# A decoder layer with eight of twelve modulation chunks computed during linear attention and the gates' products computed during softmax attention

### What does this kernel compute?

```python
cond = jax.nn.silu(c)
mod = cond @ ada_w[l] + ada_b[l]                      # (1, 1024) @ (1024, 6 * 1024)
shift1, scale1, gate1, shift2, scale2, gate2 = jnp.split(mod, 6, axis=-1)
h = rms_norm(x, norm_mix_w) * (1 + scale1) + shift1
c_q, c_kv, k_rope, slab, gate_a, gate_b = split(h @ w_in)
o_a = mla_branch(c_q, c_kv, k_rope, ...)              # softmax attention, 8 heads, 512 tokens
o_b = rwkv7_branch(slab, ...)                         # linear attention (delta rule)
merged = sigmoid(gate_a) * o_a + sigmoid(gate_b) * o_b
x = x + gate1 * (merged @ w_out)
h = rms_norm(x, norm_ffn_w) * (1 + scale2) + shift2
x = x + gate2 * moe_ffn(h, ...)                       # top 4 of 32 experts
```

### What was edited?

Four of the twelve modulation chunks stay in adaLN, the fourth in a buffer of its own. The other eight are loaded in halves of 1 MB during linear attention, where VectorE multiplies them by the conditioning vector and adds them up, 64 operations placed after its additions; the eight sums over 128 partitions go to HBM and come back in softmax attention, where TensorE adds up the partitions with eight matmuls and a row of ones, and the modulation rows are stored from there. The gates' 16 tiles are computed as plain fp32 products in softmax attention: four between the tiles of its preparation, twelve in thirds of eight matmuls between its 32 steps, all through bank 7, and the ring's chunks are put in that order. The output block applies the sigmoid to the stored tiles and multiplies them onto the branches' products. Cut to its core:

```diff
+def ada_chunk(a, j, lo=0, hi=D):
+
+    return a["ada_w"][0, lo:hi, 512 * j:512 * j + 512].rearrange("(k p) n -> p k n", p=P)
+
...
-    chunks = [rows(a["ada_w"], 512 * j, 512 * j + 512) for j in range(12)]
+    chunks = [ada_chunk(a, j) for j in range(RING)]
     chunks += [rows(a["w_in"], slab + 3 * WIDTH, slab + SLAB)]
     chunks += [rows(a["w_in"], slab + 512 * j, slab + 512 * j + 512) for j in range(3)]
     chunks += [rows(a["w_in"], 0, MLA_IN)]
+    chunks += [rows(a["w_in"], GATES + 512 * j, GATES + 512 * j + 512) for j in range(4)]
     chunks += [rows(a["w_o_mla"], 0, D), rows(a["rwkv_w_o"], 0, D)]
-    chunks += [rows(a["w_in"], GATES + 512 * j, GATES + 512 * j + 512) for j in range(4)]
     chunks += [rows(a["w_out"], 512 * j, 512 * j + 512) for j in range(2)]
     return chunks
...
-ADA0, LO, RKV, MLA, OA, OB, GA, GB, WOUT, N_CHUNKS = 0, 12, 13, 16, 17, 18, 19, 21, 23, 25
+ADA0, LO, RKV, MLA, GATE, OA, OB, WOUT, N_CHUNKS = 0, 3, 4, 7, 8, 12, 13, 14, 16
...
+LATE = 8
...
-            for i in range(RING, 12 + RING):
-                j = i - RING
-                sp.wait_ge(*pe.at(f"k{j}"))
-                sp.wait_ge(*vec.at(f"a{j}_{KD - 1}"))
-                load_chunk(g, sp, i)
...
+            sp.dma_start(g.ada_last[:, :, :], ada_chunk(a, 3)).then_inc(last_in, 16)
+            for i in range(RING):
+                sp.wait_ge(*pe.at(f"k{i}"))
+                sp.wait_ge(*vec.at(f"a{i}_{KD - 1}"))
+                load_chunk(g, sp, i + RING)
...
-            for j in range(12):
+            def modulation(j):
                 sc.wait_ge(*pe.at(f"p{j}"))
-                dst = g.mod1[:, j, :] if j < 4 else g.mod[:, (j - 4) // 2, (j % 2) * 512:(j % 2) * 512 + 512]
-                sc.copy(dst, ps[1 + j % 3][:, :]).then_inc(*act(f"mod{j}"))
-                if j == 1:
-                    sc.wait_ge(*vec.at("rstd"))
-                    for t in range(NT):
-                        sc.activation(g.xn[:, t, :], g.x[:, t, :], ACT.Copy, scale=g.rstd[:, t:t + 1]).then_inc(*act(f"xn{t}"))
+                sc.copy(g.mod1[:, j, :], ps[1 + j % 3][:, :]).then_inc(*act(f"mod{j}"))
+
+            modulation(0)
+            modulation(1)
+            sc.wait_ge(*vec.at("rstd"))
+            for t in range(NT):
+                sc.activation(g.xn[:, t, :], g.x[:, t, :], ACT.Copy, scale=g.rstd[:, t:t + 1]).then_inc(*act(f"xn{t}"))
+            modulation(2)
+            modulation(3)
+            sc.wait_ge(*vec.at("gain"))
+            for k in ks[1::2]:
+                sc.wait_ge(*pe.at(f"h{k}"))
+                sc.activation(g.hT[:, k, :], ps[bank_of[k]][:, :], ACT.Identity, bias=g.mod1_cols[:, k:k + 1], scale=g.gain[:, k:k + 1]).then_inc(*act(f"h{k}"))
...
-
...
-            for j in range(12):
-                accumulate(j)
...
-                if j == 5:
-                    for q in range(4):
-                        columns(q)
-                    ve.wait_ge(*vec.at("mcol3"))
...
-                    ve.wait_ge(*vec.at("gain"))
-                if j in (6, 7):
-                    for k in range(4 * (j - 6), 4 * (j - 6) + 4):
-                        feature(k)
...
+
+            ve.wait_ge(g.small_in, 16 * 9)
+            ve.wait_ge(*pe.at("mcol"))
+            ve.tensor_copy(g.mod1_cols[:, :], ps[0][:, 0:2 * KD]).then_inc(*vec("mcol"))
+            ve.wait_ge(*vec.at("mcol"))
+            at = ROWS["norm_mix_w"][0]
+            ve.scalar_tensor_tensor(g.gain[:, :], g.mod1_cols[:, KD:2 * KD], 1.0, g.cols[:, at:at + KD], ALU.add, ALU.mult).then_inc(*vec("gain"))
+            ve.wait_ge(*vec.at("gain"))
+            for k in ks[0::2]:
+                ve.wait_ge(*pe.at(f"h{k}"))
+                ve.tensor_scalar(g.hT[:, k, :], ps[bank_of[k]][:, :], g.gain[:, k:k + 1], g.mod1_cols[:, k:k + 1],
+                                 ALU.mult, ALU.add).then_inc(*vec(f"h{k}"))
...
-            for j in range(12):
-
-                te.wait_ge(*chunk_loaded(g, j))
+            def modulation(j):
+                te.wait_ge(*loaded(j))
...
+                    mm = te.matmul(out, g.rep[:, k, :], weights(j)[:, k, :], start=(k == 0), stop=False)
...
-                if j == 4:
-
-                    for q in range(4):
-                        te.wait_ge(*act.at(f"mod{q}"))
-                        for b in range(4):
-                            mm = te.transpose(ps[4 + q][:, 128 * b:128 * b + 128], g.mod1[:, q, 128 * b:128 * b + 128], g.ident[:, :])
-                        mm.then_inc(*pe(f"mcol{q}"))
-                if j == 5:
-                    te.wait_ge(*act.at(f"xn{NT - 1}"))
...
-                        mm.then_inc(*pe(f"h{k}"))
+
+            def features(k):
+                for t in range(NT):
+                    mm = te.transpose(ps[bank_of[k]][:, P * t:P * t + P], g.xn[:, t, P * k:P * k + P], g.ident[:, :])
+                mm.then_inc(*pe(f"h{k}"))
+
+            for j in range(3):
+                modulation(j)
+            te.wait_ge(*act.at(f"xn{NT - 1}"))
+            for k in range(5):
+                features(k)
+            te.wait_ge(*act.at("mod2"))
+            features(5)
+            modulation(3)
+
+            te.wait_ge(*act.at("mod3"))
+            for i in range(2 * KD):
+                mm = te.matmul(ps[0][:, i:i + 1], g.mod1[0:1, i // 4, P * (i % 4):P * (i % 4) + P], g.ones[0:1, 0:1], start=True, stop=True)
+            mm.then_inc(*pe("mcol"))
+            te.wait_ge(*vec.at("h0"))
+            features(6)
+            te.wait_ge(*act.at("h1"))
+            features(7)
...
-            ve.wait_ge(g.mod_out, 16)
...
+        staged = g.mod[:, :, :].rearrange("p (b k) (a n) -> p b (k a) n", b=2, n=512)
+        bias_rows = (g.w_lo, g.w_g)
+        late_in, bias_in = ([g.sem(ctx, f"{n}{i}") for i in pair] for n in ("late_in", "late_bias_in"))
+        late_ops = [f"ad{j}{k}" for j in range(LATE) for k in range(KD)]
+        spots = [f"gm{f}11" for f in fts for _ in range(2)] + [f"t{f}{l}" for l in range(1, 5) for f in fts for _ in range(2)]
+        spots += [f"tt{f}5" for f in fts for _ in range(3)] + [f"r{f}1" for f in fts for _ in range(3)]
+        late_at = {}
+        for n, spot in zip(late_ops, spots, strict=True):
+            late_at.setdefault(spot, []).append(n)
...
+        vec_names = ["zero0", "zero1"] + [x for n in vec_names for x in [n] + late_at.get(n, [])] + ["s_first"]
...
+        @block.sync
+        def _(sp):
+            def bias(j):
+                sp.dma_start(bias_rows[j % 2][0:1, :], g.a["ada_b"][:, 512 * (j + 4):512 * (j + 4) + 512]).then_inc(bias_in[j % 2], 16)
+
+            def part(j):
+                sp.wait_ge(*vec.at(f"ad{j}{KD - 1}"))
+                sp.dma_start(g.mod_parts[j], g.square[:, j % 2, :]).then_inc(g.parts_out[j % 2], 16)
+
+            sp.wait_ge(*vec.at("zero1"))
+            for j in range(LATE):
+                if j >= 2:
+                    sp.wait_ge(*vec.at(f"ad{j - 2}0"))
+                bias(j)
+                for h in pair:
+                    if j:
+                        sp.wait_ge(*vec.at(f"ad{j - 1}{4 * h + 3}"))
+                    sp.dma_start(staged[:, h], ada_chunk(g.a, j + 4, 512 * h, 512 * h + 512)).then_inc(late_in[h], 16)
+                    if h and j:
+                        part(j - 1)
+            part(LATE - 1)
...
+            for i in pair:
+                sc.wait_ge(g.parts_out[i], 16 * LATE // 2)
...
+            def late(spot):
+
+                for n in late_at.get(spot, []):
+                    j, k = int(n[2]), int(n[3])
+                    acc, before = g.square[:, j % 2, :], bias_rows[j % 2][:, :]
+                    if k % 4 == 0:
+                        ve.wait_ge(late_in[k // 4], 16 * (j + 1))
+                    if k:
+                        ve.wait_ge(*vec.at(f"ad{j}{k - 1}"))
+                        before = acc
+                    else:
+                        ve.wait_ge(bias_in[j % 2], 16 * (j // 2 + 1))
+                        if j >= 2:
+                            ve.wait_ge(g.parts_out[j % 2], 16 * (j // 2))
+                    ve.scalar_tensor_tensor(acc, staged[:, k // 4, k % 4, :], g.cond[:, k:k + 1], before, ALU.mult, ALU.add).then_inc(*vec(n))
+
+            for i in pair:
+                ve.memset(bias_rows[i][:, :], 0.0).then_inc(*vec(f"zero{i}"))
...
+                    late(f"gm{f}{r}1")
...
+                    late(f"t{f}{l}" if l < 5 else f"tt{f}{l}")
...
+                late(f"r{f}1")
...
+        (g.qkT, g.qk, g.rope, g.v_tok, g.probT, g.o_tok, g.ss2, g.ssn, g.stat, g.trig, g.ang, g.turns,
+         g.posf, g.junk2) = g.sb(ctx, qkT=([P, 2, HEADS, SEQ], F32), qk=([P, 2, 2 * HEADS, QK], F32), rope=([P, 4, 2 * HEADS, HALF], F32),
...
+        qkT = [g.qkT[0:QK, i] for i in range(2)]
+        low, high = (buf[:, :, :].rearrange("p a n -> p (a n)") for buf in (g.x, g.mod))
+        w_q, w_kv = low[:, 0:1536].rearrange("p (k n) -> p k n", k=2), low[:, 1536:2560]
```

(182 more changed lines are left out.)

150 lines of the change are left out of this document (40 added, 110 removed).

### Where does the old version spend its time?

One profiled execution on the slowest core, in us unless ns is written; L12 is line 12 of the kernel. 1 busy time (PEld: TensorE's weight loads), 2 busy tenths in 40 slices (PEclk: granted clock), 3 DMA queues, 4 the chain that ended last, 5 costly groups with the idle time before them and its releaser, 6 DMA issues.

```text
span 1950.8 us, 30583 instructions
## 1 busy us (share of the span) xinstructions
PE 1826.6 (94%) x11056; PEld 1412.6 (72%) x11056; DVE 1420.5 (73%) x1609; ACT 1090.2 (56%) x1175; POOL 338.5 (17%) x248
## 2 busy tenths in 40 slices
PE   5999999659999956999999999999999999999998
PEld 2444699348478854888888888888888888888884
DVE  3516733545234546999999999999999999999994
ACT  2013322345312123777777777777777777777771
POOL 3000240120000001122131221221312212212220
PEclk9999999769999966999999999999999999999998
DMA  9920000400131216999999999999999999999995
GB/s 349 346 78 0 2 4 4 157 0 1 43 130 44 87 57 241 381 368 366 368 371 368 367 365 373 367 370 364 369 368 368 369 372 368 371 368 369 370 361 238
DMA packets 247409, 500.39 MB, mean 256 GB/s; under 512 B 14730, under 2 KB 16839, under 8 KB 246131
## 3 DMA queue, kind: packets, MB, share of 16 engines
q1 hardware_dynamic: 235108, 480.87, 67.9%
q0 software_dynamic: 9648, 17.32, 2.4%
q10 hardware_dynamic: 2592, 1.31, 0.3%
HBM read 495.76 MB, written 21.51 MB: 265 GB/s over the span
## 4 chain that ended last, share of the span: by engine, by line
PE 61%; DVE 0%; ACT 0%; ACTq 0%; issue 0%
PE bank L1798 18%; PE bank L1796 18%; PE bank L1797 18%; PE bank L1793 2%; PE bank L1811 1%; PE bank L1783 1%; PE bank L1874 1%; PE bank L1868 1%; DVE sb_e_lo L1994 0%; ACT sb_e_hi L1880 0%; DVE sb_mod L2082 0%; DVE sb_mod L2085 0%; DVE sb_x L2087 0%; ACTq L1729 0%; DVE sb_x_lo L1991 0%; ACT sb_y L1890 0%
## 5 line engine op out<-in xcount | busy, mean ns | idle before, releaser
L1994 DVE TENSOR_TENSOR sb_e_lo<-sb_w_raw,sb_e_hi 128x2048 fp32r<-128x2048 f32 x388 | 875.6, 2284 | 1.8 <-ACT sb_e_hi L1880 1.8
L1880 ACT CAST sb_e_hi<-sb_w_raw 128x2048 fp32r<-128x2048 f32 x389 | 742.6, 1909 | 82.0 <-PE bank L1798 49.0
L1796 PE MATMUL bank<-sb_e_hi,sb_x_hi 128*128 128x512 f32 x1032 | 409.7, 397 | 0.0
L1798 PE MATMUL bank<-sb_e_hi,sb_x_lo 128*128 128x512 f32 x1032 | 404.4, 392 | 0.0
L1797 PE MATMUL bank<-sb_e_lo,sb_x_hi 128*128 128x512 f32 x1032 | 403.5, 391 | 0.0
L1965 POOL TENSOR_TENSOR sb_tick<-sb_ones 128x1 f32<-128x1 f32 x64 | 171.5, 2680 | 872.4 <-DVE sb_row L2063 697.0
L1798 PEld LDWEIGHTS bank<-sb_e_hi,sb_x_lo 128*128 128x128 f32 x1032 | 194.3, 188 | 42.6
L1797 PEld LDWEIGHTS bank<-sb_e_lo,sb_x_hi 128*128 128x128 f32 x1032 | 194.6, 189 | 40.3
L1796 PEld LDWEIGHTS bank<-sb_e_hi,sb_x_hi 128*128 128x128 f32 x1032 | 194.7, 189 | 36.6
L1796 PE MATMUL bank<-sb_e_hi,sb_a_hi 128*128 128x512 f32 x512 | 205.5, 401 | 0.0
L1798 PE MATMUL bank<-sb_e_hi,sb_a_lo 128*128 128x512 f32 x512 | 200.3, 391 | 0.0
(11 more groups left out here) (398 smaller groups left out, 2504.3 us busy)
## 6 DMA issues: line engine op xcount, KB each, us to landing
sb_w_raw<-in_w_gate_up_dram SPq DMA_DIRECT2D x262, 1024.0 KB, 6.8
sb_w_raw<-in_w_down_dram SPq DMA_DIRECT2D x128, 1024.0 KB, 7.4
sb_ring<-in_ada_w_dram SPq DMA_DIRECT2D x12, 2048.0 KB, 11.0
sb_ring<-in_w_in_dram SPq DMA_DIRECT2D x7, 2048.0 KB, 10.0
sb_x<-in_x_dram SPq DMA_DIRECT2D x2, 2048.0 KB, 13.5
sb_ring<-in_w_out_dram SPq DMA_DIRECT2D x2, 2048.0 KB, 7.9
sb_e_hi<-y_rows SPq DMA_DIRECT2D x4, 1024.0 KB, 8.4
sb_e_lo<-y_rows SPq DMA_DIRECT2D x4, 1024.0 KB, 15.6
```

The source lines that it names most:

```text
L1796: te.matmul(out, hi[:, k0 + k, :], w_hi, start=(first and k == 0 and what >= 2 * GU), stop=False)
L1798: mm = te.matmul(out, lo[:, k0 + k, :], w_hi, start=False, stop=(last and k == 3))
L1880: return sc.copy(g.e_hi[:, p % PARTS, :, :], raw(p))
L1994: return ve.tensor_tensor(g.e_lo[:, p % PARTS, :, :], raw(p), g.e_hi[:, p % PARTS, :, :].bitcast(F32), ALU.subtract).then_inc(split_done[p ...
```

### How fast was the old version?

| what | value |
| --- | --- |
| time, median of 3 runs | 1952.88 us (1952.4 to 1953.12) |
| the profiled execution: its time | 1952.62 us |
| the profiled execution: its span | 1950.8 us |
| TensorE (PE) busy | 1826.6 us, 94% |
| VectorE (DVE) busy | 1420.5 us, 73% |
| ScalarE (ACT) busy | 1090.2 us, 56% |
| GpSimd (POOL) busy | 338.5 us, 17% |

### What did the forecast say?

The prediction took TensorE to bound the kernel where the change acts, except adaLN, paced by weight chunks from HBM. Its terms, -39 + 8 + 10 - 3, summed to -24 us: 1930 us, from 1915 to 1944.

### Faster or slower?

Change in run time: +1.1%.

The kernel became slower: 1974.93 us (1969.97 to 1976.43, 7 runs) against 1952.64 us for the kernel before (8 runs), a ratio of 1.011 with a 95% interval of 1.0097 to 1.0122. The profiled execution took 1975.23 us with a span of 1973.5 us, 22.7 us more than before.

The account below looks back on a forecast made before the run.

Parts of the forecast that it names:

- 39 us gone: AdaLN, ahead of the projection: with four of twelve chunks left, the projection starts near 50 us instead of 89.53 us.
- Mostly fit into the gaps: Linear attention: VectorE's sixty-four more operations, about 38 us, mostly fit into its gaps; longer chain and load waits cost +8 us.
- The prediction's own way to a loss: Linear attention: late loads don't keep up, VectorE holds TensorE's steps some 50 us, time about 1970 us; chance of slower 0.04.
- +10 us for the late sums ahead of the query products: Before softmax attention's first products: eight 512-column matmuls, two records of 0.43 us each, and their copies cost +10 us.
- +4 us for four gate tiles in the preparation: Softmax attention's preparation: four tiles, 28 us, go where TensorE waits 20.7 us for VectorE's rotary output, costing about +4 us.
- +80 us for twelve gate tiles in the softmax steps: Softmax steps: twelve tiles, 83 us, hardly hide as TensorE is already busy; about +80 us with waits for the single bank.
- -85 us and most of a wait of 5.5 us in the output: Output block: loses the gates' 85 us and most of the 5.5 us wait for the merged halves.
- The gates' sum of -3 us: Softmax attention and output together: moving the gates, as plain fp32 instead of split in three, is worth about -3 us.

### Why was the prediction wrong?

The prediction was 1930 us, 1915 to 1944, faster; the measured time is 1974.93 us. The main cause of the outcome is that each half of the change puts its work where TensorE sets the pace and gets back less than that costs. With the gates moved alone the kernel was 18.2 us slower: 110 us of matmuls that went mostly into steps where TensorE had no room, and a bank taken from the transposes, against 94 us saved in the output block. With the late modulation parts alone it was 4.7 us slower (ratio 1.0004 to 1.0029): 32 us saved ahead of the projection, and 30 us lost in linear attention, 5 us in the preparation of queries and keys and 2 us in the projection.

Step by step, with differences between the traces of the kernels before and after unless another kernel is named:

- **"39 us gone" in adaLN**, which loses eight of its twelve chunks, came out as 34.3 us. The order of events was right; the columns and features after the fourth chunk took until 55.2 us and not 50. The projection gave 2.7 us of that back, since its first 10 us ran at a mean granted clock of 0.72, where it had been 1.00, after TensorE had been busy for 5.8 of 8.3 us.
- **"Mostly fit into the gaps", +8 us, for VectorE's 64 late operations in linear attention** is a step that failed: +29.8 us. It priced VectorE's busy share, and its waits for the loads, and nothing else. About half of the loss is the operations themselves: with 14 of the 16 loads left out and all operations kept, linear attention was 14.0 us longer than before. Of these, 6.6 us lie ahead of the levels, the rounds of matmuls and additions that make up its middle part. The first operations stand there between VectorE's multiplications with the masks, beside GpSimd, and two of them took 2.41 us; TensorE waited 7.7 us for the masks, where it had waited 1.1 us. In the levels it is 7.6 us: VectorE's idle time lay in pieces of 0.58 us between pairs of additions that TensorE's next level needs, and in one of 4.3 us after each level, and two operations of 1.53 us together went behind each pair. The operations were also longer than the 0.6 us that the prediction took: 56 of them took 0.87 us on average. The other half was not in the prediction at all: while 1 MB loads ran, TensorE stopped for 13.5 us in the middle of groups of matmuls without a wait; with 14 of the 16 loads gone these stops were 0.2 us, and with all loads and a quarter of the operations 10.3 us, linear attention being 15.8 us longer than before. The prediction's own way to a loss, VectorE standing in front of loads that don't keep up, came to only 3.3 us.
- **+10 us for the late sums ahead of the query products**: the preparation grew by 4.9 us in the kernel with the late parts alone. This term was too large.
- **+4 us for four gate tiles in the preparation** failed most after that: with the gates moved alone it grew by 22.8 us. The tiles are 64 records at 0.43 us, 27.5 us. The idle time was used, since TensorE's wait of 20.7 us for VectorE's rotary output fell to 1.4 us, but the prediction did not look at what the gates' bank was taken from. Three banks for four groups of transposes made TensorE wait 15.3 us for copies that come after ScalarE's work on the next tile, and held up the products of the tile after it: 27.5 - 19.3 + 15.3 is 23.5 us. In the whole change, with a fourth bank put back, the preparation was 11.3 us shorter and the kernel 11.1 us faster.
- **+80 us for twelve gate tiles in the softmax steps** was nearly right: +87.7 us. 192 records at 0.43 us are 83 us, and 6.6 us went on waits for the one bank; hardly anything was hidden, since TensorE had been busy 20.00 of 20 us there before.
- **-85 us and most of a wait of 5.5 us in the output** was right: -94.1 us, and the wait for the merged halves fell from 5.5 to 0.2 us.
- **The gates' sum of -3 us** was thus +16.1 us in the spans with the gates moved alone. Even with nothing else wrong there was little to win: 256 fp32 records at 0.43 us, 110 us, replaced 384 split ones at 0.227 us, 87 us.

### What carries over to other kernels?

Before work is moved under another block, ask what each engine there does next and who waits for it: idle time that is cut into pieces shorter than the work, and lies between two steps of a dependent chain, is not free. Count a buffer or bank that the moved work takes from its host as part of the price, by looking at when it is emptied and by which engine in what order. Bulk loads beside a stream of very short matmuls (66 TensorE instructions per us here) are not free either, even where nothing in the program waits for them.

### What did the runs show of the hardware?

The stops of TensorE above were not expected: up to 2.3 us each, inside groups of matmuls with no wait, 13.5 us in all while 1 MB loads ran, and 0.2 us with 14 of the 16 loads left out. They lie whole multiples of 256 TensorE instructions apart, and each ends 1.2 to 1.6 us after a packet of the instruction queue has landed.

VectorE's late operation took longer while GpSimd worked. The timelines of VectorE and GpSimd after, with two operations at a time when GpSimd runs and when it doesn't, and GpSimd's eight maskings; then the same maskings before:

```profile
202.55 2.41 DVE L916 SCALAR_TENSOR_TENSOR sb_square<-sb_mod,sb_cond,sb_square 128x512 f32<-128x512 f32 x2
...
249.14 1.53 DVE L916 SCALAR_TENSOR_TENSOR sb_square<-sb_mod,sb_cond,sb_square 128x512 f32<-128x512 f32 x2
...
199.19 13.97 POOL L843 TENSOR_TENSOR sb_x<-sb_ring,sb_level_mask 128x512 f32<-128x512 f32 x8 [173.83 <-DVE sb_ring L927]
```

```profile
230.83 9.91 POOL L821 TENSOR_TENSOR sb_x<-sb_ring,sb_level_mask 128x512 f32<-128x512 f32 x8 [205.59 <-DVE sb_ring L885]
```

Two late operations took 2.41 us beside GpSimd and 1.53 us without it, and the eight maskings 13.97 us beside them, 9.91 us before. The Trainium skill, "SBUF — State Buffer", section "SBUF: two separate sides", says that a VectorE operation with two SBUF inputs and a GpSimd operation that reads SBUF exclude each other on a shared pair of ports; the late operation has two such inputs, and both lengthened times agree.
